# Three stages of a two-block transformer forward pass: conv taps and halved output split, second block entered from unscaled deviations, last down projection by token

## The edit

It changes three stages.

1. First block: the convolution's matmuls run after both tiles of chunk 6, not between them; VectorE splits chunk 5 ahead of making the convolution's input; the first chunk of the output projection is split in two halves, and its first four inputs go to one tile, then to the other.
2. Between the blocks: the tiles less their mean (times the layer norm's gain, plus its bias times the deviation) are carried into the even projection, not the normalised ones. The projection takes its first two chunks together (`first_pair`), VectorE scales each projected tile when it reads it, and the value tiles are scaled by token on ScalarE. The 16 gate columns leave the weight stream and have a small tile of their own, so the projection has 12 chunks, not 13, and each step of attention comes one chunk later.
3. Last down projection: tokens are the stationary side (128 by 128) and 512 features the moving side, in two halves of 22 steps for each of two token tiles. The residual is transposed during the projection; the squares are summed by token in the activation that squares; the result is made by token and stored in three parts.

```diff
@@ GpSimd, TensorE: what goes between the blocks
-                for k in range(KD):
-                    pe.matmul(ps[3][:, 0:1], ones[:], bias_sq[:, k:k + 1], start=k == 0, stop=k == KD - 1)
...
-            def result_squares():
-                seen.skip(t_ready, KD // 2 * (3 * LAYERS - 1))
-                for k in range(KD):
-                    if k % 2 == 0:
-                        pe.wait_ge(t_ready, seen.next(t_ready))
-                    pe.matmul(ps[5][:, 0:S], gain_bias[:, k, :], y[:, k, META:T], start=k == 0, stop=k == KD - 1)
-                for k in range(KD):
-                    pe.wait_ge(squared, seen.next(squared))
-                    last = pe.matmul(ps[4][:, 0:S], ones[:], last_sq[:, k, :], start=k == 0, stop=k == KD - 1)
-                last.then_inc(var_ready, 1)
@@ TensorE: last down projection
+            def down_by_token():
+                for c in range(TOK_CHUNKS):
+                    pe.wait_ge(w_ready, chunk_is_split(c))
...
+                    for t in range(2):
+                        tok = slice(t * P, (t + 1) * P)
+                        for i in range(TOK_UNITS):
+                            half, k = divmod(c * TOK_UNITS + i, FT)
+                            cols = slice(i * TOK_COLS, (i + 1) * TOK_COLS)
+                            last = mm3(ps[4 + 2 * half + t][:, 0:TOK_COLS], (g_hi[:, k, tok], g_lo[:, k, tok]),
+                                       (w_hi[:, st.wslot(c), cols], w_lo[:, st.wslot(c), cols]), k == 0, k == FT - 1)
+                            if k == FT - 1:
+                                last.then_inc(half_done, 1)
...
+                    elif c == 7:
+                        pe.wait_ge(x_ready, 2)
+                        pe.wait_ge(eps_col, 1)
+                        for b in range(4):
+                            t, half = divmod(b, 2)
+                            for n in range(4):
+                                last = pe.transpose(ps[b][:, n * P:(n + 1) * P],
+                                                    h[:, 4 * half + n, META + t * P:META + (t + 1) * P], ident[:])
+                            last.then_inc(out_t, 1)
@@ TensorE: first block
-                    if c == 6:
+                    if c == CONV_AT:
+                        conv_taps()
...
-                project_first(range(2))
+                pe.wait_ge(half_ready, l + 2)
+                for k in range(4):
+                    pe.wait_ge(mix_ready, seen.next(mix_ready))
+                    mm3(ps[4][:, first.lo:T], wpair(st.wslot(0), k), gpair(k, T), k == 0, False)
                 pe.wait_ge(z_copied, seen.at(z_copied, 21 - 22))
                 scale_rows()
-                project_first(range(2, 4))
+                pe.wait_ge(w_ready, chunk_is_split(0))
+                for k in range(4):
+                    mm3(ps[5][:, first.lo:T], wpair(st.wslot(0), KD + k), gpair(k, T), k == 0, False)
@@ TensorE: even projection
-                if 1 <= c < UN + 4:
-                    step_a(c - 1)
-            in_tiles(EVEN_GROUPS, EVEN_ORDER, EVEN_TOKEN, (P, P), 3, z2_copied, S, between)
+                if c >= 2:
+                    step_a(c - 2)
+            first_pair()
+            for c in range(2, EVEN_CHUNKS):
...
+                between(c)
+            st.c += EVEN_CHUNKS
+            step_a(EVEN_CHUNKS - 2)
@@ ScalarE: between the blocks, and the end
+            def passage(col, blocks):
...
+                for k in range(KD + 1):
+                    if k < KD:
...
+                        act.activation(xk(k), y[:, k, META:T], ACT.Copy, scale=vcol(LAYERS - 1, V_LN + 32 + k))\
+                            .then_inc(x0_ready, 1)
+                    if k:
+                        carried(k - 1, col)          # h_hi of the tile, and its square
+                        if k - 1 in (2, 5):
+                            split_next(blocks, 0, 2, False, (k - 1) // 3, 1)
+            def square_half(half, t):
...
+                act.activation(unread[:], ps[4 + 2 * half + t][:, 0:TOK_COLS], ACT.Square,
+                               accum_out=tok_sq[:, t, half:half + 1]).then_inc(tok_squared, 1)
@@ VectorE: first block, between the blocks, the even tiles, and the end
+                split_next(2 * KD, 0, 5)
                 dve.wait_ge(z_copied, seen.at(z_copied, 4))
                 dve.tensor_tensor(upad[:, :, TAPS - 1:TAPS - 1 + T], ca[:], cg[:], ALU.mult).then_inc(conv_in, 1)
                 dve.wait_ge(conv_in, seen.next(conv_in))
-                split_next(2 * KD, 0, 5)
...
+                for k in range(KD):
+                    dve.wait_ge(x0_ready, k + 1)
+                    dve.scalar_tensor_tensor(xk(k), std[:, 0:S], vcol(LAYERS - 1, V_LN + 40 + k), xk(k),
+                                             ALU.mult, ALU.add).then_inc(v_ready, 1)
+                    if k in (0, 2):
+                        less_mean(2 + k // 2)
+                    if k:
+                        low(k - 1, col)
...
+                    dve.tensor_tensor(dst[:, i, :], bank[:, 0:S], (dev_s if dst in (qa, qb) else inv_s)[:],
+                                      ALU.mult).then_inc(z2_copied, 1)
...
+                for t in range(2):
+                    token_deviation(1, t).then_inc(dev_in, 1)
+                    gained(1, t)
+                    dve.wait_ge(std_ready, seen.next(std_ready))
+                    link(dve.reciprocal(tok_r[:, t, 1:2], tok_r[:, t, 0:1]))
+                    for lo, hi in ((0, TOK_COLS), (TOK_COLS, D)) if t else ((0, D),):
+                        result(t, lo, hi)
@@ SyncE: the store
-            for half_d in range(2):
-                sp.wait_ge(out_c, KD // 2 * (half_d + 1))
...
+            for n, (t, lo, hi) in enumerate(((0, 0, D), (1, 0, TOK_COLS), (1, TOK_COLS, D))):
+                sp.wait_ge(out_ready, n + 1)
+                sp.dma_start(a["out"][t * P:(t + 1) * P, lo:hi], f_last[:, t, lo:hi]).then_inc(stored, 16)
```

More of the change, by code:

```diff
@@ L282, in forward @@
         att = even("att", [P, 2, 4, P])
+        gate_w = even("gate_w", [P, KD, TAIL])
         za = place("za", [P, 2, S], offset=sq_at)
@@ L684, in _ @@
                 residual_sums(1, l == LAYERS - 1)
[L686 to L689, removed]
+            pool.wait_ge(var_done, 3 * LAYERS)
+            pool.dma_start(gate_w[:], a["gate_w"]).then_inc(uvec_loaded, 16)
+            pool.wait_ge(uvec_loaded, 32)
+            gains = uvec[:, U_RMS:U_RMS + KD].rearrange("p (k n) -> p k n", n=1).broadcast_to([P, KD, TAIL])
+            pool.tensor_tensor(gate_w[:], gate_w[:], gains, ALU.mult).then_inc(gate_w_ready, 1)
             def divide(units):
@@ L985, in gate_tile, with in_tiles @@
                         k = 4 * half + g
-                        col = (k * tiles + e) * P
-                        last = pe.matmul(bank[TAIL * g:TAIL * (g + 1), 0:S], raw[:, slot, col:col + TAIL], y[:, k, 0:S],
+                        last = pe.matmul(bank[TAIL * g:TAIL * (g + 1), S:2 * S], gate_w[:, k, :], xk(k),
                                          start=half == 0, stop=half == 1)
-                return last
-            def in_tiles(sizes, order, by_token, tokens, banks, copied, n, between, shifted=0, inside=lambda c: None):
+                last.then_inc(gate_ready, 1)
+            def in_tiles(sizes, order, by_token, tokens, banks, copied, n, between, shifted=0):
                 z = 0
@@ L1051, in in_tiles @@
                                                k == 0, k == KD - 1)
-                            last.then_inc(raw_used if order is EVEN_ORDER and order[z] == GATE_TILE else
-                                          chunk_used if e == tiles - 1 else tile_ready, 1)
+                            last.then_inc(chunk_used if e == tiles - 1 else tile_ready, 1)
                             z += 1
-                            if e == 0:
-                                inside(c)
                     between(c)
@@ L1239, in step_a @@
                           lambda u, hd, kt: va[:, kt, hd * 64:hd * 64 + 64],
-                          lambda u: pe.wait_ge(z2_copied, 4 * (u // 2) + 2),
-                          lambda u: pe.wait_ge(z2_copied, 4 if u < 4 else 12))
+                          lambda u: pe.wait_ge(z2_copied, (2, 4, 6, 11)[u // 2]),
+                          lambda u: pe.wait_ge(va_copied, 1 if u < 4 else 2))
             def between(c):
-                if c == 4:
+                if c == 2:
+                    pe.wait_ge(sum_in, seen.next(sum_in))
+                    pe.wait_ge(inv_ready, 1)
+                    for t in range(2):
+                        last = pe.matmul(ps[7][:, t:t + 1], inv_s[:, t * P:(t + 1) * P], ones[:, 0:1],
+                                         start=True, stop=True)
+                    last.then_inc(tok_mm, 1)
+                elif c == 3:
+                    pe.wait_ge(z2_copied, 4)
+                    gate_tile(ps[3])
+                elif c == 4:
+                    pe.wait_ge(va_copied, 1)
                     pe.wait_ge(z2_copied, 7)
```

(128 more changed lines are left out.)

443 lines of the change are left out of this document (230 added, 213 removed).

## What the kernel has to compute

```python
def first_block(x, ...):                      # two layers, 16 meta rows + 256 tokens, D = 1024
    h = layer_norm(concat([meta, x]), ...)
    for l in range(DEPTH):
        h = layer_norm(ALPHA * h + 0.5 * swiglu_ffn(h, ffn1_w13[l], ffn1_w2[l]), ln_g[l, 0], ln_b[l, 0])
        mix = token_mix(h, w_in[l], pool_w[l], ..., conv_dw[l], ..., w_out[l])   # pooling, conv of 31 taps, retention
        h = layer_norm(ALPHA * h + mix, ln_g[l, 1], ln_b[l, 1])
        h = layer_norm(ALPHA * h + 0.5 * swiglu_ffn(h, ffn2_w13[l], ffn2_w2[l]), ln_g[l, 2], ln_b[l, 2])
    return h[:, N_META:]

def second_block(x, ...):                     # one even and one odd layer
    for layer in range(DEPTH):
        h = rmsnorm(x, norm_mix_pre[layer])
        y = mix_even(h, ...) if layer % 2 == 0 else mix_odd(h, ...)
        x = x + rmsnorm(y, norm_mix_post[layer])
        h = rmsnorm(x, norm_ffn_pre[layer])
        f = swiglu(h, ffn_w_gate[layer], ffn_w_up[layer], ffn_w_down[layer])
        x = x + rmsnorm(f, norm_ffn_post[layer])
    return x

def mix_even(h, w_in, w_out, ...):            # the first mixer after the first block
    qa, ka, va, qb, kb, vb, rb, gb = split_cols(h @ w_in, L0_IN_SIZES)
    o_a = dilated_attention(heads(qa), heads(ka), heads(va))
    o_b = gla(qb, kb, vb, rb, gb, ...)
    return concatenate([o_a, o_b]) @ w_out
```

## Baseline

| what | value |
|---|---|
| median time | 1736.93 us |
| profiled execution, its own time | 1736.3 us |
| span of the profiled execution | 1734.5 us |
| TensorE busy | 1664.4 us (96%) |
| VectorE busy | 1144.7 us (66%) |
| ScalarE busy | 815.5 us (47%) |
| GpSimd busy | 253.0 us (15%) |
| DMA | 279.88 MB, mean 161 GB/s |

### Profiler output for the unedited kernel

How to read it: one execution, slowest core, us unless ns; L and a number is a source line. 1 busy time by engine, 2 the same in 40 slices (tenths; PEclk the granted TensorE clock), 3 DMA queues, 4 the chain that set the end, 5 groups by cost and what they waited for, 6 DMA issues and landing times.

```text
span 1734.5 us, 32054 instructions
## 1 busy us (share of the span) xinstructions
PE 1664.4 (96%) x13320; PEld 1615.4 (93%) x13320; DVE 1144.7 (66%) x1520; ACT 815.5 (47%) x1059; POOL 253.0 (15%) x236
## 2 busy tenths in 40 slices
PE   7999999899999999999899998998999999989998
PEld 6999998899999999998899997888999998989997
DVE  5555586785557755586786646656766578776664
ACT  5334374563345433375563434664443445453332
POOL 1001410400042001510400052311000020020000
PEclk9999999999999999999999998998999999999998
DMA  5455453344454455453455552432455533245551
GB/s 213 169 182 192 163 184 111 143 170 173 176 197 146 170 182 192 151 184 120 146 201 185 204 191 73 153 143 106 146 193 197 191 122 110 77 144 194 182 212 67
DMA packets 38786, 279.88 MB, mean 161 GB/s; under 512 B 4800, under 2 KB 5952, under 8 KB 8864
## 3 DMA queue, kind: packets, MB, share of 16 engines
q1 hardware_dynamic: 36720, 270.86, 44.0%
q0 software_dynamic: 1968, 7.63, 1.4%
HBM read 274.97 MB, written 1.05 MB: 159 GB/s over the span
## 4 chain that ended last, share of the span: by engine, by line
PE 79%; DVE 8%; ACT 6%; issue 3%; DMA 2%; POOL 1%; SPq 1%; ACTq 0%; POOLq 0%; DVEq 0%
PE bank L718 24%; PE bank L720 24%; PE bank L719 24%; ACT w_hi L1486 4%; DVE w_lo L2119 4%; DMA raw<-in_up_w 1%; PE bank L1083 1%; DMA u<-upad 1%; SPq L577 1%; POOL h L646 1%; ACT h L1543 1%; POOL acc L653 1%; ACT h_hi L1542 0%; PE bank L1112 0%; PE bank L1069 0%
## 5 line engine op out<-in xcount | busy, mean ns | idle before, releaser
L2119 DVE TENSOR_TENSOR w_lo<-raw,w_hi 128x2048 fp32r<-128x2048 f32 (+4 forms) x235 | 575.9, 2451 | 263.0 <-ACT w_hi L1486 262.5
L718 PE MATMUL bank<-h_hi,w_hi 128*128 128x272 f32 (+1 forms) x2296 | 661.0, 288 | 22.0 <-DVE h_lo L2270 10.0
L720 PE MATMUL bank<-h_hi,w_lo 128*128 128x272 f32 (+1 forms) x2296 | 657.9, 287 | 0.0
L719 PE MATMUL bank<-h_lo,w_hi 128*128 128x272 f32 (+1 forms) x2296 | 656.6, 286 | 0.0
L1486 ACT ACTIVATE w_hi<-raw 128x2048 fp32r<-128x2048 f32 (+3 forms) x238 | 477.4, 2006 | 320.0 <-PE bank L720 185.5
L718 PEld LDWEIGHTS bank<-h_hi,w_hi 128*128 128x128 f32 x2296 | 436.3, 190 | 28.9 <-issue 20.6
L720 PEld LDWEIGHTS bank<-h_hi,w_lo 128*128 128x128 f32 x2296 | 436.6, 190 | 0.0
L719 PEld LDWEIGHTS bank<-h_lo,w_hi 128*128 128x128 f32 x2296 | 435.4, 190 | 0.1
L718 PE MATMUL bank<-g_hi,w_hi 128*128 128x256 f32 (+1 forms) x1312 | 377.0, 287 | 9.4 <-DVE w_lo L2119 7.5
L720 PE MATMUL bank<-g_hi,w_lo 128*128 128x256 f32 (+1 forms) x1312 | 372.4, 284 | 0.0
L719 PE MATMUL bank<-g_lo,w_hi 128*128 128x256 f32 (+1 forms) x1312 | 372.1, 284 | 0.0
(11 more groups left out here) (393 smaller groups left out, 1824.8 us busy)
## 6 DMA issues: line engine op xcount, KB each, us to landing
raw<-in_up_w SPq DMA_DIRECT2D x111, 1024.0 KB, 4.8
raw<-in_down_w SPq DMA_DIRECT2D x48, 1408.0 KB, 5.9
raw<-in_in_w SPq DMA_DIRECT2D x20, 1024.0 KB, 4.8
raw<-in_up_w SPq DMA_DIRECT2D x16, 1152.0 KB, 5.1
raw<-in_out_w SPq DMA_DIRECT2D x16, 1024.0 KB, 4.8
raw<-in_even_w SPq DMA_DIRECT2D x12, 1024.0 KB, 4.8
raw<-in_odd_w SPq DMA_DIRECT2D x6, 1024.0 KB, 4.8
diag<-in_conv_w POOLq DMA_DIRECT2D x2, 1024.0 KB, 6.1
```

What stands on the lines that cost most here:

```text
L718: pe.matmul(out, w[0], x[0], start=first, stop=False)
L719: pe.matmul(out, w[0], x[1], start=False, stop=False)
L720: return pe.matmul(out, w[1], x[0], start=False, stop=last)
L2119: last = dve.tensor_tensor(lo[:, b:n], raw[:, slot, b:n], hi[:, b:n].bitcast(F32), ALU.subtract)
```

## Timing with the edit

Run time went down by 1.3%.

The changed kernel takes 1713.36 us (median of four runs, 1711.37 to 1718.26) against 1736.55 us before (four runs): 23.2 us less, ratio 0.9867 with a 95% interval of 0.9843 to 0.9891. The time lies within 1.2 us of the predicted 1714.5 us. The profiled execution took 1714.1 us, with a span of 1712.3 us, 22.2 us shorter than before.

The account below looks back on a forecast made before the run. The prediction took TensorE to bound nearly everything; 11.5 - 1 + 5 + 8 - 2 + 1 = 22.5 us off 1736.9 gave 1714.4 us. It predicted 1714.5 us, between 1707 and 1722 us, with 0.95 for faster.

Parts of the forecast that it names:

- 10.5, 7 and 5 us: Net savings forecast between the blocks (11.5 less 1), at the end (8 less 2 plus 1) and in the first block.
- 11.5 us off: Between the blocks: norm matmuls, a reciprocal and full normalisation leave the 17.7 us gap, saving 11.5 us.
- but give 1 us back: Even projection: more ScalarE and VectorE work per tile, and the last attention step uncovered, cost 1 us.
- 2.5 us per layer: First block: later convolution taps and the halved split save 2.5 us per layer, 5 us in all.
- 8 us saved: Kernel end: of 14.5 us after the last projection, about 6.5 us remain by token, saving 8 us.
- 2 us back: Last projection: transposes moved into it cost TensorE about 3.5 us, less 1.3 us of summing matmuls.
- 1 us for the pace: Last projection: half as many matmuls, of 512 columns, save up to 3 us if part is fixed per matmul; 1 counted.
- The way to the other side: Even stage: VectorE brings ten later chunks 2.7 us late each, eating the 22.5 us; end at 1741 us, held unlikely.

## Review

### Why the prediction came out right in total, and where it was off

**What moved the time.** The change takes 23.2 us off because TensorE, which does nearly all the work in sequence, spends less time at three places on anything but products with weights. Part of that is waiting and part is work that is gone: of the 22.2 us that the profiled span lost, 9.2 us are idle time of TensorE and 13.0 us busy time. In the gap between the blocks its busy time fell from 11.1 to 2.3 us, as norm matmuls left it, and behind the last projection from 6.4 us to none. Each part was also timed alone against 1736.05 us: entering the second block from unscaled deviations took 8.9 us off (ratio 0.9947, interval 0.9928 to 0.9965), the last down projection by token 8.9 us (0.9949, 0.9932 to 0.9965), and the later convolution taps with the halved split 5.6 us (0.9970, 0.9960 to 0.9980). Their sum is 23.4 us, so by the medians they neither help nor hinder each other. The prediction had 22.5 us in total, made of 10.5, 7 and 5 us.

**Between the blocks: the gap was sized well, the give-back was not.** The prediction took 11.5 us off the wait of TensorE between the last down matmul and the first even matmul. The traces show 18.0 us before and 6.1 us after: 11.9 us. Two reciprocals over 128 by 256, of 1.74 and 1.75 us, and two rounds of norm matmuls, 3.8 and 3.6 us, are out of that chain. The step that failed is "but give 1 us back": it came to nearly 5 us. From the first even matmul to the start of the recurrent part (the recurrence that follows the even projection), three profiles with the old passage read 87.7, 87.0 and 86.4 us (mean 87.0), and three with the new one 93.0, 91.8 and 90.6 us (mean 91.8). New waits make up 2.0 to 3.2 us of that, and the rest, which differs from execution to execution, is the clock. TensorE's waits in that stretch before:

```profile
PE bank L718 <- DVE h_lo L2245: 6.6, 1, 6.6
PE bank L1230 <- POOL att_p L697: 1.3, 1, 1.3
PE bank L1259 <- ACT rb L1952: 0.5, 1, 0.5
PE bank L718 <- ACT qa L1937: 0.2, 1, 0.2
```

and after, in the profile with 93.0 us:

```profile
PE bank L724 <- DVE h_lo L2364: 4.6, 2, 3.7
PE bank L1274 <- DVE inv_s L2378: 1.4, 1, 1.4
PE bank L1243 <- ACT y L2022: 0.9, 1, 0.9
PE bank L1256 <- POOL att_p L700: 0.9, 1, 0.9
PE bank L1230 <- DVE ka L2919: 0.4, 1, 0.4
PE bank L1323 <- issue: 0.4, 1, 0.4
```

The first line of each holds the gap's own wait (6.6 and 3.7 us). What is left is 2.0 us before and 4.9 us after. The new ones are the second tile's low part, 0.9 us (VectorE was still taking the mean off a pair of tiles, in 1.25 us); the inverse deviation, 1.4 us, which the value tiles by token need at once; the first scaled keys, 0.4 us; and at the end the attention step that no chunk covers any more, 0.9 us with an issue wait of 0.4. The prediction named the last and the heavier load of VectorE, but not that the projection now waits for the deviation in its third chunk.

The clock has the rest. TensorE was granted 0.97 over the 87.7 us before, and after 0.78 for 15.3 us, 0.92 for 21.3 and 1.00 for 56.4: about (0.22 x 15.3) + (0.08 x 21.3) = 5.1 us worth of clock lost, against 0.03 x 87.7 = 2.6. The 2.9 us of waits and 2.5 us of clock add up to 5.4 us, for the 5.3 us that this profile lost in the stretch. With the part between the blocks alone, the same 3.7 us of waiting in the gap was followed by a clock of 1.00; the waits were 5.2 us in place of 4.9, and the stretch took 90.6 us. With 30 further matmuls put into the gap the clock stayed at 1.00 over the first two weight chunks of the even projection in both profiles. That pair of chunks took 15.1 us at a granted clock of 0.77, 13.9 us at 0.80, and 12.6 us at 1.00, with the gap filled (twice) or not (once). So a fall to 1.2 GHz behind the gap is shown to stretch that pair by up to 2.5 us, but not in every execution. The Trainium skill, page "TensorE: Matmul & The Clock Gate", section "What's actually happening", says that an idle array falls to 1.2 GHz and that activity brings 2.4 GHz back; by that rule the filled gap keeps its clock, and the trace agrees (1.00, against 0.77 and 0.80 unfilled), though one unfilled gap kept its 1.00 too. The end of the kernel did not show the gain: 1714.01 us with the matmuls and 1712.77 us without, on one chip. So filling the gap shortens that stretch by 2.7 us, by two profiles of each, and brings nothing measurable in the whole. In those profiles the part ahead of the gap took 2.0 us longer with the matmuls, by a dip of the clock that one of the others lacked and by a weight chunk for which ScalarE waited 1.2 us longer; whether the matmuls have to do with the latter is not known. That the first pair is paced by the other two engines at 15 us is refuted; that fewer dips of the clock make this kernel faster is not shown.

**First block: right, a little low.** The prediction gave 2.5 us per layer for the convolution's DMA and the splits, 5 us in all. Alone it was 5.6 us, and the waits fell by 4.3 us in layer 0 (7.7 to 3.4) and by 1.9 us in layer 1 (4.7 to 2.8). Most of that is the splits (3.2 to 0.8 and 3.3 to 1.0 us). The DMA's wait went in layer 0 (1.7 us to none) and stayed in layer 1 (1.4 to 1.8 us), which the prediction did not foresee and no run explains. The later taps and the order of that split were not timed apart from the halved output split.

**The end: right in size, one term by luck.** Predicted: 8 us saved behind the projection, 2 us back for transposes in it, 1 us for the pace. Measured in the traces: 14.3 - 5.6 = 8.7 us; 1.7 us for the 16 transposes and 0.4 us for the sums by token; and 118 ns per matmul of 256 columns against 231 ns per matmul of 512, so 528 x 118 - 264 x 231 ns = 1.3 us. That makes 7.9 us; the 8.9 us timed alone differs from it by less than its interval. The 2 us back came out by luck. They were 3.5 us for the transposes less 1.3 us of summing matmuls; the transposes took half of that, and the summing matmuls that left (0.59 and 0.70 us in the trace) stood behind the projection, at 1720.03 and 1720.66 us, where the 8 us already counted them. The Trainium skill, page "TensorE: Matmul & The Clock Gate", section "Back-to-back issue gap", gives N / 2.4 + 2.5 ns as the isolated gap of a warm matmul of N columns; an estimate by it is 109 and 216 ns, and 0.7 us saved. Both paces measured here, in a stream with a weight load for each matmul, are 7 to 8% slower. From the two paces an estimate is 0.44 ns per column and 5 ns per matmul, so nearly all of the time goes by the columns.

**The way to the other side that the prediction named** was that VectorE, which now scales the projected tiles, would come late in each later chunk, 2.7 us each time. It did not: no wait of TensorE for a low weight part appears in the even projection, and VectorE was busy for 40.0 of its last 56.4 us.

So the total was right partly by balance: against the parts timed alone, the prediction took 1.6 us too much off between the blocks (10.5 for 8.9 us), 1.9 us too little at the end (7 for 8.9) and 0.6 us too little in the first block (5 for 5.6). By the traces the first of these is larger: the part between the blocks took off 11.9 - 4.8 = 7.1 us up to the recurrent part, and one pair of profiles shows 1.1 us gained behind its start (34.7 us from 1158.9 to 1193.6 us before, 33.6 us from 1146.4 to 1180.0 us after).

### What to carry to other kernels

Where one engine does nearly everything in sequence, list its waits by stretch and cost the change stretch by stretch: three estimates of 5 to 10.5 us each were all within 2 us of what each part did alone, and they added up. When a normalisation is deferred, charge what must wait for the deviation later on, and allow for a slower clock just behind the gap that remains; here the two took back 4.8 of 11.9 us. At the end of a kernel, put the reduced quantity on the partitions: a reciprocal over 128 by 1 took 0.15 us where 128 by 256 took 1.75 us.

### What the runs showed of the hardware beyond that

- TensorE's pace on these float32 high and low parts was 118 ns for 256 moving columns and 231 ns for 512, both with a weight load for each matmul: halving the number of weight loads for the same columns gained only 2%.
- The granted clock need not be the same at the same place in two executions of one kernel: over 336 to 348 us one profile of the full change was granted 0.86 and another 1.00, with the same instructions. Behind the same 3.7 us of waiting between the blocks, three profiles were granted 0.77, 0.80 and 1.00.
- A stretch can be 2.7 us shorter in both profiles of a variant, with its median 1.2 us longer: a gain of that size in one stretch of a kernel of 1.7 ms is not yet a gain at its end, and only the medians, compared on one chip, show whether it is.
